# Projection order of a two-branch decoder step, and the engine that applies the output norm and the residual sum

**Profiler page.** How to read it: one execution, slowest core, us unless ns; L and a number is a source line. 1 busy time by engine, 2 the same in 40 slices (tenths; PEclk the granted TensorE clock), 3 DMA queues, 4 the chain that set the end, 5 groups by cost and what they waited for, 6 DMA issues and landing times.

```text
span 2621.1 us, 66409 instructions; the slowest of 8 cores (2597.0 to 2621.1 us)
## 1 busy us (share of the span) xinstructions
PE 2273.4 (87%) x19856; PEld 1359.3 (52%) x19856; DVE 1686.8 (64%) x4424; ACT 1372.2 (52%) x2804; POOL 1340.5 (51%) x1704
## 2 busy tenths in 40 slices
PE   2578989899899999989778999999899999899985
PEld 1235555555555555555545555555555555555553
DVE  1256667667666766766647667667666766766764
ACT  0335555555555555555435555555555555555553
POOL 1135565555555555555544554555555455455554
PEclk8889999999999999999989999999999999999997
DMA  9774655554454444333585333333343333333322
GB/s 162 122 119 97 110 89 109 101 102 98 95 109 83 100 91 91 77 84 89 122 197 157 84 66 87 82 75 76 84 88 65 85 84 64 89 80 75 78 76 66
DMA packets 409725, 249.40 MB, mean 95 GB/s; under 512 B 370080, under 2 KB 371232, under 8 KB 408736
## 3 DMA queue, kind: packets, MB, share of 16 engines
q1 hardware_dynamic: 394656, 193.23, 34.0%
q0 software_dynamic: 14720, 51.91, 10.4%
HBM read 158.03 MB, written 50.86 MB: 80 GB/s over the span
## 4 chain that ended last, share of the span: by engine, by line
DVE 22%; POOL 22%; PE 19%; issue 16%; ACT 11%; DMA 7%; DVEq 1%; another core or an unknown queue 1%; POOLq 1%; ACTq 1%; SPq 0%
PE R L262 12%; POOL Gb L783 6%; POOL xr L786 5%; ACT Gb L514 5%; DVE O L600 4%; POOL Tst L853 4%; DVE Gb L649 3%; PE R L254 3%; DVE ssh L635 3%; ACT PTr L507 2%; DVE kt L657 2%; DMA qaT<-xn 2%; POOL msy L774 2%; DMA OaT<-O 2%; POOL rsh L848 2%
## 5 line engine op out<-in xcount | busy, mean ns | idle before, releaser
L254 PE MATMUL R<-Win,xT 128*128 128x512 bf16 (+1 forms) x4608 | 1008.9, 372 | 62.2 <-DMA xT<-xn 39.9
L254 PEld LDWEIGHTS R<-Win,xT 128*128 128x128 bf16 x4608 | 434.5, 99 | 533.6 <-issue 112.6
L262 PE MATMUL R<-xT,Win 128*128 128x128 bf16 x8192 | 536.2, 230 | 189.5 <-DVE Gb L620 145.8
L262 PEld LDWEIGHTS R<-xT,Win 128*128 128x128 bf16 x8192 | 504.8, 103 | 214.4 <-issue 208.3
L760 POOL TENSOR_TENSOR qt<-qs,Qb 128x256 bf16<-128x256 f32 x128 | 87.4, 683 | 527.3 <-ACT Qb L525 527.3
L613 DVE TENSOR_TENSOR PTr<-PTr,prv 128x512 bf16<-128x512 bf16 x240 | 145.9, 646 | 309.5 <-ACT PTr L501 309.0
L649 DVE TENSOR_TENSOR_SCAN Gb<-scm,Gb 128x520 f32<-128x520 bf16 x128 | 159.0, 1242 | 190.8 <-ACT Gb L514 190.8
L344 PE MATMUL R<-Wout,OhT 128*128 128x512 bf16 x1024 | 256.4, 385 | 11.4 <-DMA OhT<-O 11.4
L344 PE MATMUL R<-Wout,OaT 128*128 128x512 bf16 x1024 | 242.6, 380 | 3.6 <-DVE Wout L555 3.6
L514 ACT ACTIVATE Gb<-Xb,fa,fb 128x128 f32<-128x128 f32 x512 | 210.2, 485 | 60.0 <-POOL Gb L788 59.8
L450 ACT ACTIVATE Xb<-xt 128x1024 f32<-128x1024 f32 x64 | 67.7, 1057 | 287.9 <-DVE kt L658 268.5
(11 more groups left out here) (97 smaller groups left out, 3887.7 us busy)
## 6 DMA issues: line engine op xcount, KB each, us to landing
xt<-x SPq DMA_DIRECT2D x64, 512.0 KB, 3.7
xr<-x SPq DMA_DIRECT2D x64, 512.0 KB, 4.7
x<-xr SPq DMA_DIRECT2D x32, 512.0 KB, 3.1
out<-xr SPq DMA_DIRECT2D x32, 512.0 KB, 3.1
w<-w_in POOLq DMA_DIRECT2D x16, 800.0 KB, 9.0
Win<-w_in POOLq DMA_DIRECT2D x6, 2048.0 KB, 64.2
Win<-w POOLq DMA_DIRECT2D x6, 2048.0 KB, 20.2
Wout<-w_out POOLq DMA_DIRECT2D x1, 4096.0 KB, 33.0
```

Of the source, the lines that this page charges most:

```text
L254: mm = e.matmul(P_[:, 0:n], lhsT=xT[:, c, :], rhs=Win[:, c, c0:c0 + n], start=(c == 0), stop=(c == 7))
L262: mm = e.matmul(P_[:, a * 128:(a + 1) * 128], lhsT=Win[:, c, c0 + a * 128:c0 + (a + 1) * 128], rhs=xT[:, c, :], start=(c == 0), stop=(c == 7))
```

**Old kernel.**

| | before |
|---|---|
| time, median of 3 runs | 2681.67 us (2630.59 to 2756.36) |
| time of the profiled execution | 2622.6 us |
| its span, slowest core | 2621.1 us |
| spans of the 8 cores | 2597.0 to 2621.1 us |
| mean granted TensorE clock | 0.954 to 0.961 |
| busy TensorE / VectorE / ScalarE / GpSimd | 87% / 64% / 52% / 51% |

**Computes.**

```python
h = rms_norm(x, g_pre)
q_h, f_h, i_h, z_h, q_a, k_a, v_a, z_a = split(h @ w_in)   # 1024 each; k_a, v_a 128
# HGRN2: 8 heads, 128x128 state, f = lb + (1 - lb) * sigmoid(f_h), k = 1 - f
#   S_t = diag(f_t) S_{t-1} + (1 - f_t) i_t^T ;  o_t = S_t^T silu(q_h)_t
o_h = rms_norm(hgrn2(silu(q_h), f_h, i_h, lb), g_head) * silu(z_h)
# attention: 16 query heads, 2 key heads of 64, rotary, window 128, a sink per head
o_a = sliding_window_attention(rotary(q_a), rotary(k_a), v_a, sinks) * silu(z_a)
y = concat([o_h, o_a]) @ w_out
x = x + rms_norm(y, g_post)
```

**Change tried.** The projection order within a step becomes forget logits, HGRN queries, attention queries, keys and values, and then as before. Of tile m, the second attention scores come after the first group, the last weighted values (`pv(m, 1)`) between the two halves of the HGRN queries, the HGRN scores after them; `ring` and the bank numbers follow. The multiplication by the inverse root and the residual sum, two passes on GpSimd, become one pass on VectorE (`y_sum`); the roots and the clearing of the sums' zeros stay on GpSimd. VectorE does the rotary products after `gate_attention(m, 1)`, the HGRN score masks and the copy of the state, between the state updates. The squares of x go to `PTr` and come after the HGRN queries' activation, the rotary products of the keys go to `PTr` too, and the state's decay factor is first copied to `xe`. SyncE transposes the queries ahead of the keys and issues the next tile's transpose ahead of the store of the result. The weights are loaded in the new order.

```diff
@@ sp
                 if g < N:
+                    e.wait_ge(e_qa, 2 * (g + 1))
+                    e.dma_start_transpose(out=qaT[:], in_=qa[:]).then_inc(d_qaT, 16)
                     e.wait_ge(e_kdup, g + 1)
                     e.wait_ge(e_qkc, 4 * g)
                     e.dma_start_transpose(out=kT[g % 2][:], in_=kdup[:].rearrange("p a u c -> p (a u c)")).then_inc(d_kT, 16)
-                    e.wait_ge(e_qa, 2 * (g + 1))
-                    e.dma_start_transpose(out=qaT[:], in_=qa[:]).then_inc(d_qaT, 16)
...
@@ pe
-                    tokens_out(g, 0, CQA, 512, p_qa)
-                if m >= 0 and not new:
-                    qk_cur(m, 1)
-                if g < N:
-                    tokens_out(g, 1, CQA + 512, 512, p_qa)
-                    tokens_out(g, 2, CKV, 256, p_kv)
-                    channels_out(g, 3, CF, p_f)
-                if m >= 0 and not new:
-                    pv(m, 1)
-                if g < N:
-                    channels_out(g, 4, CF + 512, p_f)
-                if m >= 0 and not new:
-                    scores(m, 0)
-                    scores(m, 1)
-                if g < N:
-                    channels_out(g, 5, CQ, p_q)
-                    channels_out(g, 6, CQ + 512, p_q)
+                    channels_out(g, 0, CF, p_f)
+                if m >= 0:
+                    qk_cur(m, 1)
+                if g < N:
+                    channels_out(g, 1, CF + 512, p_f)
+                    channels_out(g, 2, CQ, p_q)
+                if m >= 0:
+                    pv(m, 1)
+                if g < N:
+                    channels_out(g, 3, CQ + 512, p_q)
+                if m >= 0:
+                    scores(m, 0)
+                    scores(m, 1)
+                if g < N:
+                    tokens_out(g, 4, CQA, 512, p_qa)
+                    tokens_out(g, 5, CQA + 512, 512, p_qa)
+                    tokens_out(g, 6, CKV, 256, p_kv)
...
@@ act
             def x_squares(g):
-                    e.wait_ge(e_kt, 2 * (g - 1))
-                    e.wait_ge(e_Sp, np_(g - 1))
+                    e.wait_ge(e_pv, 4 * (g - 1))
...
-                e.activation(out=Xf[:, 0:1024], in_=xt[:], func=AF.Square, accum_out=ssx[:]).then_inc(e_xsq, 1)
+                e.activation(out=PTr[:, 1, :], in_=xt[:], func=AF.Square, accum_out=ssx[:]).then_inc(e_xsq, 1)
...
-                    if g + 1 < N:
-                        x_squares(g + 1)
                     for h in range(2):
                         e.wait_ge(p_f, 2 * g + h + 1)
-                        e.wait_ge(e_kt, 2 * g)
-                        e.wait_ge(e_Sp, np_(g))
-                        e.wait_ge(e_xsq, min(g + 2, N))
+                        if m >= 0:
+                            e.wait_ge(e_kt, 2 * m + h + 1)
+                            e.wait_ge(e_xe, m + 1)
...
@@ dve
+            def y_sum(m):
+                e.wait_ge(e_yrs, m + 1)
+                e.wait_ge(c_yt, 2 * (m + 1))
+                e.wait_ge(d_xr, 16 * (m + 1))
+                e.scalar_tensor_tensor(out=xr[:], in0=yt, scalar=rsy[:], in1=xr[:], op0=ALU.mult, op1=ALU.add).then_inc(e_yadd, 1)
...
-                if m >= 0:
-                    state(m, 0)
-                    sum_squares(m, 0)
-                    state(m, 1)
-                    sum_squares(m, 1)
+                for h in range(2):
+                    if g < N:
...
+                        e.wait_ge(p_qa, 2 * g + h + 1)
...
+                        if h == 1:
+                            e.wait_ge(e_xsq, min(g + 2, N))
+                        rot_products(R[(15 * g + 4 + h) % 4][:], dst, 8).then_inc(c_rot, 1)
+                    if m >= 0:
+                        state(m, h)
+                        sum_squares(m, h)
...
                 if g + 1 < N:
                     normed(g + 1)
+                if m >= 1:
+                    y_sum(m - 1)
...
@@ pool
-                e.tensor_scalar_mul(out=yt, in0=yt, scalar1=rsy[:]).then_inc(e_ymul, 1)
-                e.wait_ge(e_ymul, m + 1)
-                e.wait_ge(d_xr, 16 * (m + 1))
-                e.tensor_tensor(out=xr[:], in0=yt, in1=xr[:], op=ALU.add).then_inc(e_yadd, 1)
...
-                        e.wait_ge(e_mc, 4 * (g + 1))
-                        e.tensor_tensor(out=Tv, in0=Tv, in1=Xb[:, :, 0, 64:65].broadcast_to([128, 8, 128]), op=ALU.mult).then_inc(e_Sp, 1)
+                        e.wait_ge(e_xe, g + 1)
+
+                        e.wait_ge(e_kt, 2 * (g + 1))
+                        e.tensor_tensor(out=Tv, in0=Tv, in1=xe[:].unsqueeze(2).broadcast_to([128, 8, 128]), op=ALU.mult).then_inc(e_Sp, 1)
```

More of the change, by code:

```diff
@@ L90, in build_program @@
         qe = sb("qe", [128, 8], F32)
+        xe = sb("xe", [128, 8], F32)
         ssx = sb("ssx", [128, 1], F32)
@@ L103, in build_program @@
         M = [ps("M%d" % i) for i in range(4)]
-        Xf = Xb[:].rearrange("p a h c -> p (a h c)")
         Qf = Qb[:].rearrange("p a h c -> p (a h c)")
@@ L110, in build_program @@
         yt = Gf[:, 0:1024]
-        tk = qs[:].rearrange("p a t -> p (a t)")[:, 0:256].rearrange("p (i c) -> p i c", i=4)
+        tk = PTr[:, 0, 0:256].rearrange("p (i c) -> p i c", i=4)
         PT = PTr.bitcast(BF16).rearrange("p g (b r n) -> p g b r n", b=2, r=2)
@@ L130, in build_program @@
         e_qa, e_kr, e_kdup = (sem("e_" + n) for n in ("qa", "kr", "kdup"))
-        e_ln, e_scan, e_X, e_Q, e_kt, e_qt, e_Tq, e_qe, e_Sp, e_Sbf = (sem("e_" + n) for n in ("ln", "scan", "X", "Q", "kt", "qt", "Tq", "qe", "Sp", "Sbf"))
+        e_ln, e_scan, e_X, e_Q, e_kt, e_qt, e_Tq, e_qe, e_xe, e_Sp, e_Sbf = (sem("e_" + n) for n in ("ln", "scan", "X", "Q", "kt", "qt", "Tq", "qe", "xe", "Sp", "Sbf"))
         e_As, e_A, e_O, e_kv, e_T, e_osq, e_red, e_hms, e_hrs, e_Oh = (sem("e_" + n) for n in ("As", "A", "O", "kv", "T", "osq", "red", "hms", "hrs", "Oh"))
         e_qkp, e_qkc, e_xp, e_xc, e_mp, e_mc, e_pv, e_den, e_rden, e_Oa = (sem("e_" + n) for n in ("qkp", "qkc", "xp", "xc", "mp", "mc", "pv", "den", "rden", "Oa"))
-        e_ysq, e_ysum, e_yms, e_yrs, e_ymul, e_yadd, e_z = (sem("e_" + n) for n in ("ysq", "ysum", "yms", "yrs", "ymul", "yadd", "z"))
+        e_ysq, e_ysum, e_yms, e_yrs, e_yadd, e_z = (sem("e_" + n) for n in ("ysq", "ysum", "yms", "yrs", "yadd", "z"))
         def later(g):
@@ L205, in sp @@
                         e.dma_start(out=gpost[:], in_=g_post[1:2, :].partition_broadcast(128)).then_inc(d_gp, 16)
[L206 to L209, removed]
                 if g + 1 < N:
@@ L214, in sp @@
                     load_cs(g + 1)
[L215 to L219, removed]
+                if m >= 1:
+                    x_dst = x1 if (m - 1) < NT and NL > 1 else out
+                    e.wait_ge(e_yadd, m)
+                    e.dma_start(out=x_dst[rows(m - 1), :], in_=xr[:]).then_inc(d_st, 16)
+                if g + 2 < N:
+                    load_x(g + 2)
+                if g + 2 == NT and NL > 1:
+                    e.dma_start(out=gpre[:], in_=g_pre[1:2, :].partition_broadcast(128)).then_inc(d_gpre, 16)
                 if 0 <= m < N:
@@ L231, in ring @@
                     if jp <= 1:
-                        e.wait_ge(c_rot, 2 * gp + jp + 1)
-                    elif jp == 2:
+                        e.wait_ge(c_th, 2 * gp + jp + 1)
+                    elif jp <= 3:
+                        e.wait_ge(c_qs, 2 * gp + jp - 1)
+                    elif jp <= 5:
+                        e.wait_ge(c_rot, 2 * gp + jp - 3)
+                    elif jp == 6:
                         e.wait_ge(c_VA, gp + 1)
                         e.wait_ge(c_krot, gp + 1)
[L236 to L239, removed]
                     elif jp <= 8:
@@ L352, in pe @@
                 new = g % NT == 0 and g < N
-                if new and m >= 0:
-                    qk_cur(m, 1)
-                    pv(m, 1)
-                    scores(m, 0)
-                    scores(m, 1)
                 if g < N:
@@ L361, in pe @@
                     if new:
-                        e.wait_ge(d_w[l]["qa"], 16)
-                    tokens_out(g, 0, CQA, 512, p_qa)
-                if m >= 0 and not new:
+                        e.wait_ge(d_w[l]["f"], 16)
+                    channels_out(g, 0, CF, p_f)
+                if m >= 0:
                     qk_cur(m, 1)
                 if g < N:
-                    tokens_out(g, 1, CQA + 512, 512, p_qa)
+                    channels_out(g, 1, CF + 512, p_f)
                     if new:
-                        e.wait_ge(d_w[l]["kv"], 16)
-                    tokens_out(g, 2, CKV, 256, p_kv)
-                    if new:
-                        e.wait_ge(d_w[l]["f"], 16)
-                    channels_out(g, 3, CF, p_f)
-                if m >= 0 and not new:
+                        e.wait_ge(d_w[l]["q"], 16)
+                    channels_out(g, 2, CQ, p_q)
+                if m >= 0:
                     pv(m, 1)
                 if g < N:
-                    channels_out(g, 4, CF + 512, p_f)
-                if m >= 0 and not new:
```

(132 more changed lines are left out.)

**Estimate beforehand.** TensorE was taken to bound the kernel; 1.5 to 2 us less idle time a step over 62 steps takes 95 to 125 us off about 2622 to 2681, giving 2550 us, range 2475 to 2640.

**Outcome.** The edit saved 6.1% of the run time.

| | before | after |
|---|---|---|
| time, median of 4 runs | 2656.53 us (2630.59 to 2756.36) | 2536.24 us (2465.3 to 2719.26) |
| ratio of the undisturbed runs | | 0.9388, 95% interval 0.9313 to 0.9463 |
| time of the profiled execution | 2622.6 us | 2465.3 us |
| spans of the 8 cores | 2597.0 to 2621.1 us | 2440.6 to 2463.7 us |
| busy TensorE / VectorE / ScalarE / GpSimd | 87% / 64% / 52% / 51% | 91% / 65% / 55% / 40% |

In some runs, such as those of 2719.26 and 2598.03 us, the cores of one die show a lower granted clock than the others (0.81 to 0.82, and 0.89) and take longer; the ratio leaves such runs out on both sides.

The account below looks back on a forecast made before the run.

Parts of the forecast that it names:

- one wait for a bank: TensorE's fourth projection group waits for VectorE to read the output projection's second half: 54.1 of 75 us idle, 23 times.
- What stays of that wait: At the fourth projection group, TensorE arrives at about 1017.5 to 1018, bank nearly free; about 0.5 us of wait stays.
- The wait for the keys: HGRN scores come at about 1020, while the keys end at 1020.09: a few tenths of a us more.
- The size of the gain: Less TensorE idle time: 1.5 to 2 us a step, over 62 steps 95 to 125 us, or 3.6 to 4.7%.
- The two passes on GpSimd are free to move: GpSimd loses two passes, one of 2.85 us; VectorE gains one where it waits for attention weights, taken as free.
- The strongest way to the other side: Late query transpose delays the next tile's; 3.5 us wait a step makes a 1.5 loss, about 2760 us; slower: 0.07.

**Why the prediction was right, and which term was too small.**

The main cause of the measured 6.1% is the order of the projections. Before, TensorE came to its fourth group of a step when VectorE had not yet read the output projection's bank, waited 2.4 us, and then often ran the group at the lower clock (1.95 us at full clock, 2.7 us in the mean). Two measurements show that this wait was the cost. With the second half of the output projection read earlier in the kernel before, and nothing else changed, the wait fell to 1.2 us, the group behind it took 1.95 us, and the time fell by 3.8% (ratio 0.9618). With a wait of 2.9 us put back at that group in the changed kernel, the step of layer 2 went from 34.6 to 38.8 us, where it had been 38.6 before the change. A third rules out GpSimd's lighter load: with the output norm and the sum put back on GpSimd the changed kernel kept its time (ratio 0.9403, against 0.9388). That it was the order that ended the wait is read from the traces and was not run by itself: in layer 2 TensorE is ready for the fourth group 1.9 us later in the step than before, and the bank is read 0.5 us earlier.

Point by point:

- That TensorE bounds the kernel, and that one wait for a bank holds most of its idle time: right. The wait is all but gone and TensorE is busy for 886 of 900 us in layer 2.
- What stays of that wait: said to be about 0.5 us a step, as TensorE would come to the fourth group 7.0 to 7.5 us behind the start of the step's projections and the bank be nearly free, and a few tenths for the keys. In layer 2 the read ended at 6.9 us (7.4 before, in the mean) and the group started at 7.0. About 0.1 us of the wait stayed there, and 0.3 us under another name: TensorE now waits for the mask of the weights just ahead of the group (7.1 us in 900, 25 times). The wait for the keys did not come. So this term was right in size. Why the read comes 0.5 us earlier is open; ScalarE's logarithms waited 59.8 us in all for the sums' zeros before and not at all after, but what that was worth was not tested by itself.
- The size of the gain, 1.5 to 2 us a step for 62 steps: this is the step that failed, by two terms of opposite sign. In layer 2 a step fell by 4.0 us, from 38.59 to 34.57: 2.8 us of idle time, 1.2 us of clock. The prediction priced idle time alone and took the group of 3.56 us behind the wait for a busy TensorE; it was one of 1.95 us at a granted clock of 0.52. In layer 1 a step fell by 0.8 us only, from 38.46 to 37.69, on the core whose steps are counted here, and by 0.9 to 1.6 us on the seven others.
- Why layer 1 gained little: the transfers that convert layer 2's weights were now issued 1.3 us ahead of the transpose of the gated HGRN outputs, which then took 5.14 us and not 1.22, and TensorE waited 79.3 us for it in all (11.4 us of that once, at the change of layers). The prediction moved the transposes and did not ask what else runs at their new time. The changed kernel shows it within layer 1: its 22 steps with such a transfer took 38.5 us, no less than before, the five behind the last one 34.1. Issued ahead of GpSimd's rotary sums these transfers held nothing up: steps of 34.3 us, 2383.8 us in all, about 3% less than the changed kernel (ratio to the kernel before 0.9093, against 0.9388). So the reorder was worth about 9%, and a third of it was given back. The kernel before had nothing to win by that move as far as its own trace shows: its steps took 38.4 us with such a transfer and 38.6 without. The Trainium skill says in "DMA: Bandwidth & Descriptors", section "Issuing engines are not separate DMA queues", that transfers of all issuing engines run on the same 16 DMA engines and interleave. The trace agrees: 1.22 us became 5.14 on another queue than that of the conversion.
- The two passes on GpSimd are free to move: right, with no measurable difference between GpSimd and VectorE.
- The strongest way to the other side, a late transpose of the attention queries of 3.5 us a step: it did not come. TensorE waited 4.4 us for it in 900 us of layer 2. Its kin in layer 1, a transpose met by other traffic, did.

The two errors partly cancelled: 157 us were saved where 95 to 125 were forecast. What stays open is how much of the gain needs VectorE's new order as well: the rotary products now come behind the score masks. In the old order they held TensorE for 0.9 us a step once the first wait had shrunk; the new projection order and VectorE's new order were not tried apart, nor were the smaller parts of the change (the squares of x at another time and in another buffer, the copy of the decay factor, the order of the transposes).

**What to carry to other kernels.**

Price a wait of the bounding engine by what the group behind it costs as well: compare its duration with the same group elsewhere in the step, here 3.56 us against 1.95, before counting it as work. When a reorder moves a transfer that the bounding engine waits for, lay its new time beside every other queue's issues, also those that occur in only one phase of the program, and look at the step length in each phase after the change; an average over the phases hid a gain of 4.0 us and one of 0.8.

**What the runs showed of the hardware that was not expected.**

- The lower clock did not follow every wait of the same length. Behind 2.5 us of idle time a group of 32 matmuls took anything from 1.95 to 3.54 us; behind waits of 1.5 us and less for the bank, in the kernel before with the bank read earlier, it took 1.95 us at a granted clock of 1.00.
- Two cores of the changed kernel ran from 160 to 400 us at a granted clock of 0.79 to 0.89, from 250 us on with hardly any idle time. On core 3, groups of 8 matmuls of 512 columns took 2.27 us there and 1.90 us elsewhere:

```profile
250.00:340.00 90.00, 87.22 (x644) 0.79 0.45 99
```

```profile
286.07 2.27 PE L254 MATMUL R<-Win,xT 128*128 128x512 bf16 x8
```

  That is neither full nor half speed. The Trainium skill, in "TensorE: Matmul & The Clock Gate", section "Seeing it yourself", tells of a level between the two, 13/16 of the full clock, to which a limiter of the peak current takes a whole die. The level of these rows is near it. That the whole die goes there they do not bear out: from 280 to 400 us cores 2 and 3 had 0.85 and 0.84, cores 0 and 1 of the same die 0.96 and 0.94. What lowered the clock here stays open.
